# Two-layer encoder trunk on 8 cores: the second embedding product moved into the last LayerNorm, and one weight split moved forward

### Which function is being tuned?

```python
for i in range(2):                       # D_MODEL 1024, SEQ 1024, fp32
    h = retention_mixer(x, ...) if i == 0 else swa_sink_mixer(x, ...)
    x = layer_norm(alpha * x + h, ln_mix_g[i], ln_mix_b[i])
    x = layer_norm(alpha * x + square(relu(x @ mlp_w1[i])) @ mlp_w2[i], ln_ffn_g[i], ln_ffn_b[i])
    gate = sigmoid(x @ ple_w_gate[i])                # 1024 x 1024
    x = x + gate * (p[i] @ ple_w_proj[i])            # p[i]: 1024 x 256, ple_w_proj[i]: 256 x 1024

# inside retention_mixer
q, k, v, g = split(x @ w_in)                         # g: 2048 wide, the retention gate
scores = einsum('bnihd,bnjhd->bnhij', qc, kc) * decay
y = silu(g) * head_layer_norm(o, gn_g);  h = y @ w_out
```

### What was edited?

- `ple_w1` becomes a direct chunk and moves in the load order from ahead of the first layer's gate to ahead of the last gate. The jobs `ple1` move to the last LayerNorm, in place of `keep_busy`, as four raw fp32 products; ScalarE's copies of the results move with them. The split of p[1] (`pw1`) goes.
- The fifth chunk of the retention gate is split during the scores: on ScalarE after the seventh of eight score tiles, on VectorE ahead of the low parts of the last two.

```diff
-    return chunk[0] in ("w_o", "ple_w0", "gate0", "swa_kv", ...
+    return chunk[0] in ("w_o", "ple_w0", "gate0", "ple_w1", "swa_kv", ...
 # load order
     plan += [("down0", c) for c in range(4 * KT)]
-    plan += [("ple_w1", c) for c in range(2)]
     plan += [("gate0", m) for m in range(KT)]
...
+    plan += [("ple_w1", c) for c in range(2)]
     plan += [("gate1", c) for c in range(2 * KT // 2)]
 # TensorE
             def ple1(c):
                 b = bank(("ple1", c))
-                w_form(b, 1, lambda k: own(pw1, k)).then_inc(bank_full[b], 1)
+                w_direct(b, lambda k: p_raw1[:, k, :], True, True).then_inc(bank_full[b], 1)
...
             unscaled("gate0", 1)
-            for c in range(2):
-                ple1(c)
             for m in range(FIRST, KT):
...
-            keep_busy(("x3_turn", 0), 15, idt)
+            for c in range(2):
+                ple1(c)
             turned_ahead("x3_turn", QUARTERS)
 # ScalarE
-                    if pair == 0 and t in (JT // 2, JT - 3):
+                    if pair == 0 and t in (JT // 2, JT - 3, JT - 2):
-                        split(AHEAD[NTH["w_g", 0] + (t > JT // 2)])
+                        split(AHEAD[NTH["w_g", 0] + (t > JT // 2) + (t > JT - 3)])
...
-                if m < 2:
-                    ple1(m)
...
             root(1)
-            turned("x3_turn", range(QUARTERS))
+            ple1(0)
+            turned("x3_turn", range(2))
+            ple1(1)
+            turned("x3_turn", range(2, QUARTERS))
 # VectorE
                     dv.tensor_tensor(halves(decayed[:, t % 2]), ps[:, b, 0:2 * WIN], halves(masks[:, n % MASK_SLOTS]),
                                      ALU.mult).then_inc(free(job), 1)
+                    if pair == 0 and t == JT - 1:
+                        split(AHEAD[NTH["w_g", 0] + 2])
                     if t > 0:
                         lo(t - 1)
```

More of the change, by code:

```diff
@@ L86, in direct @@
 def direct(chunk):
-    return chunk[0] in ("w_o", "ple_w0", "gate0", "swa_kv", "swa_o", "gate1") or (chunk[0] == "up0" and chunk[1] < FIRST)
+    return chunk[0] in ("w_o", "ple_w0", "gate0", "ple_w1", "swa_kv", "swa_o", "gate1") or (chunk[0] == "up0" and chunk[1] < FIRST)
 def chunk_plan():
@@ L154, in job_plan @@
     jobs += [("gate0", m) for m in range(FIRST)] + [(name, 1) for name in norm_jobs]
-    jobs += [("ple1", c) for c in range(2)] + [("gate0", m) for m in range(FIRST, KT)]
+    jobs += [("gate0", m) for m in range(FIRST, KT)]
     jobs += [("kv", c) for c in range(2)] + [("swa_q", 0), ("v_turn",)]
@@ L170, in job_plan @@
             jobs += [("h_turn", j - 1)]
+    jobs += [("ple1", c) for c in range(2)]
     jobs += [("x3_turn", 0), ("x3_turn", 1), ("gate1", 0), ("x3_turn", 2), ("x3_turn", 3), ("gate1", 1), ("gate1", 2)]
@@ L192, in bank_plan @@
             b = BANKS - 2 + job[1]
-        elif job[0] in ("ple0", "ple1"):
-            b = place[(("stat", "stat_sq")[job[1] % 2], 0 if job[0] == "ple0" else 1)][0]
+        elif job[0] == "ple0":
+            b = place[("stat", "stat_sq")[job[1] % 2], 0][0]
         else:
@@ L199, in bank_plan @@
                 turn += turn % 2
-            ring = BANKS - 2 if job in (("swa_q", 1), ("q_turn", 1)) or job[0] in ("up1", "h_turn", "logits", "p_turn", "heads", "x2_turn", "x3_turn") else BANKS
+            ring = BANKS - 2 if job in (("swa_q", 1), ("q_turn", 1)) or job[0] in ("up1", "h_turn", "logits", "p_turn", "heads", "x2_turn", "x3_turn", "ple1") else BANKS
             b = turn % ring
@@ L228, in last_chunk @@
         return NTH["down0", 4 * i + 3]
-    if name == "ple1":
-        return NTH["ple_w1", i]
     if name in ("swa_q", "up1"):
@@ L349, in build @@
         p_raw1 = fixed("p_raw1", [P, PLE_T, OWN])
-        p_raw0, pw1 = fixed("p_raw0", [P, PLE_T, WIN]), fixed("pw1", [P, PLE_T, 2, OWN], F32R)
+        p_raw0 = fixed("p_raw0", [P, PLE_T, WIN])
         idt = fixed("idt", [P, P])
@@ L453, in build @@
         xp_done, xp_sq = sem("xp_done"), sem("xp_sq")
-        p_hi, p_lo = sem("p_hi"), sem("p_lo")
         ln_sums, ln_var, ln_sd, ln_rstd, ln_z, x_hi, x_res, x_lo = (
@@ L914, in y_ready @@
                     pe.wait_ge(y_done, h + 1)
-            pe.wait_ge(p_lo, 1)
+            pe.wait_ge(const_in, 16 * CONSTS)
             own_heads = (RET_HEADS - 1) * DV_T
@@ L1230, in _ @@
                     act.wait_ge(const_in, 16 * CONSTS)
-                    act.activation(pw1[:, :, 0, :], p_raw1[:], ACT.Copy).then_inc(p_hi, 1)
             def scores(pair):
@@ L1390, in _ @@
             for m in range(KT):
-                split(min(AHEAD[last_chunk(("down0", m))], NTH["ple_w1", 1]))
+                split(min(AHEAD[last_chunk(("down0", m))], NTH["down0", 4 * KT - 1]))
                 if m > 0:
@@ L1620, in _ @@
                     dv.sem_inc(free(("rows",)), 1)
-            dv.wait_ge(p_hi, 1)
-            dv.tensor_tensor(pw1[:, :, 1, :], p_raw1[:], pw1[:, :, 0, :].bitcast(F32), ALU.subtract).then_inc(p_lo, 1)
+            dv.wait_ge(const_in, 16 * CONSTS)
             dv.tensor_scalar(neg_sink[:], sink[:], -1.0, None, ALU.mult).then_inc(const_set, 1)
@@ L1923, in _ @@
                 job = ("down0", m)
-                residual(1, job, m, min(AHEAD[last_chunk(job)], NTH["ple_w1", 1]))
+                residual(1, job, m, min(AHEAD[last_chunk(job)], NTH["down0", 4 * KT - 1]))
             norm(1)
```

### Where does the old version spend its time?

How to read it: one execution, slowest core, us unless ns; L and a number is a source line. 1 busy time by engine, 2 the same in 40 slices (tenths; PEclk the granted TensorE clock), 3 DMA queues, 4 the chain that set the end, 5 groups by cost and what they waited for, 6 DMA issues and landing times.

```text
span 670.7 us, 10186 instructions; the slowest of 8 cores (666.7 to 670.7 us)
## 1 busy us (share of the span) xinstructions
PE 658.5 (98%) x3860; PEld 599.9 (89%) x3860; DVE 448.5 (67%) x687; ACT 326.2 (49%) x525; POOL 60.7 (9%) x76
## 2 busy tenths in 40 slices
PE   7999999999999999999999999999999999999998
PEld 6788888999999999999999999999999657888874
DVE  3564443588737786655678888666477767989882
ACT  4422221176625554304367665555255567777642
POOL 0065463400001000000200000000000000000000
PEclk9899999999999999999999999999999999999999
DMA  8924337177632755668984576877567987899980
GB/s 247 312 91 149 104 116 140 51 224 229 226 123 64 252 184 133 214 219 253 296 297 160 190 229 228 237 230 236 169 228 223 325 313 252 282 315 338 330 301 32
DMA packets 40641, 143.21 MB, mean 214 GB/s; under 512 B 4816, under 2 KB 5888, under 8 KB 40592
## 3 DMA queue, kind: packets, MB, share of 16 engines
q1 hardware_dynamic: 38304, 135.55, 62.8%
q0 software_dynamic: 2288, 7.00, 4.2%
HBM read 141.22 MB, written 1.31 MB: 213 GB/s over the span
## 4 chain that ended last, share of the span: by engine, by line
PE 91%; DVE 4%; DMA 2%; issue 1%; ACT 1%; POOL 1%; SPq 0%; DVEq 0%; ACTq 0%
PE ps L722 22%; PE ps L697 12%; PE ps L726 10%; PE ps L739 5%; PE ps L743 5%; PE ps L742 5%; PE ps L824 4%; PE ps L829 4%; PE ps L828 4%; PE ps L871 3%; PE ps L875 3%; PE ps L874 3%; PE ps L752 3%; DMA raw<-in_x_feat 2%; PE ps L855 2%
## 5 line engine op out<-in xcount | busy, mean ns | idle before, releaser
L1560 DVE TENSOR_TENSOR wl<-raw,wh 128x1024 fp32r<-128x1024 f32 x112 | 138.5, 1250 | 32.7 <-ACT wh L1196 31.9
L1196 ACT ACTIVATE wh<-raw 128x1024 fp32r<-128x1024 f32 x112 | 117.0, 1055 | 87.2 <-PE ps L722 70.5
L722 PE MATMUL ps<-xw,wh 128*128 128x384 f32 x376 | 108.0, 360 | 1.4 <-DVE wl L1560 1.4
L726 PE MATMUL ps<-xw,wl 128*128 128x192 f32 x376 | 94.2, 250 | 0.0
L722 PEld LDWEIGHTS ps<-xw,wh 128*128 128x128 f32 x376 | 70.5, 188 | 1.7 <-issue 1.6
L726 PEld LDWEIGHTS ps<-xw,wl 128*128 128x128 f32 x376 | 71.8, 191 | 0.2
L722 PE MATMUL ps<-h,wh 128*128 128x384 f32 x216 | 62.4, 361 | 0.0
L726 PE MATMUL ps<-h,wl 128*128 128x192 f32 x216 | 54.5, 252 | 0.0
L824 PE MATMUL ps<-xs,wh 128*128 128x512 f32 x126 | 51.0, 404 | 3.1 <-DVE xs L1560 2.7
L829 PE MATMUL ps<-xs,wl 128*128 128x512 f32 x126 | 50.2, 399 | 0.0
L828 PE MATMUL ps<-xs,wh 128*128 128x512 f32 x126 | 50.2, 398 | 0.0
(11 more groups left out here) (348 smaller groups left out, 1494.4 us busy)
## 6 DMA issues: line engine op xcount, KB each, us to landing
raw<-in_down SPq DMA_DIRECT2D x41, 512.0 KB, 4.8
raw<-in_up SPq DMA_DIRECT2D x35, 512.0 KB, 6.5
raw<-in_w_g SPq DMA_DIRECT2D x16, 512.0 KB, 4.6
raw<-in_x_tok SPq DMA_DIRECT2D x16, 512.0 KB, 4.9
raw<-in_w_v SPq DMA_DIRECT2D x16, 512.0 KB, 4.5
raw_window<-in_up SPq DMA_DIRECT2D x9, 512.0 KB, 6.2
raw_window<-in_down SPq DMA_DIRECT2D x9, 512.0 KB, 8.6
raw<-in_w_q SPq DMA_DIRECT2D x8, 512.0 KB, 6.4
```

The lines of the kernel that those rows point to most:

```text
L722: first = pe.matmul(ps[:, b, 0:2 * WIN], wh[s][:, w], x, start=k == 0, stop=False)
L726: mm = pe.matmul(ps[:, b, WIN:2 * WIN], wl[s][:, w], x[:, 0], start=False, stop=k == chunks * KT - 1)
L1196: act.activation(wh[slot][:], raw[r][:], ACT.Copy).then_inc(raw_hi, 1)
L1560: dv.tensor_tensor(lo, src, hi.bitcast(F32), ALU.subtract).then_inc(raw_lo, 1)
```

### What were the times without the change?

| what | value |
|---|---|
| time, median of 3 runs | 672.6 us (671.67 to 729.38) |
| profiled execution, own time | 672.44 us |
| its span, slowest core | 670.7 us |
| spans of the 8 cores | 666.7 to 670.7 us |
| TensorE (PE) busy | 658.5 us, 98% |
| VectorE (DVE) busy | 448.5 us, 67% |
| ScalarE (ACT) busy | 326.2 us, 49% |
| chain that ended last | PE 91%, DVE 4%, DMA 2% |

### Faster or slower?

New time over old: 0.9971, so close to no change.

The changed kernel takes 671.41 us (median of 19 runs, 669.42 upward) against 673.52 us for the kernel before on the same chips; the ratio is 0.9971, with a 95% interval of 0.996 to 0.9983. The gain is real and small, about 2 us; 3.2 us were forecast.

The account below looks back on a forecast made before the run. TensorE, busy for 98% of the span, was taken to bound the kernel. From 672.6 us, gains of 2.7 and 0.7 us and a loss of 0.2 us gave 669.4 us, range 667.8 to 671.4 us.

Parts of the forecast that it names:

- Sum: 672.6 - 2.7 + 0.2 - 0.7 = 669.4 us: Whole kernel: starting time, less gate-stage gain of 2.7 us, plus last LayerNorm loss of 0.2, less retention gate gain of 0.7.
- The embedding product between the gate jobs: First layer's gate: twelve split products occupy 2.9 us with nothing hidden there; removing them was booked as 2.7 us gained.
- The last LayerNorm loses 0.2 us: Last LayerNorm: four raw fp32 products replace dummies, ending 0.2 to 0.3 us past the transpose's possible start; loss 0.2 us.
- The retention gate gains 0.7 us: Retention gate: the 1.4 us wait for the fifth chunk's low part goes, 0.7 us of new wait appears.
- The sixth chunk's low part: Retention gate: made at 142.76 us before, it would come about a microsecond later while wanted 1.4 us sooner.
- The strongest way to a slower kernel: Kernel's end: embedding chunks landing some 5 us after the last hidden product idle TensorE, giving about 674.5 us.

### Why was the prediction wrong in its size?

**The cause of the measured outcome.** The change shortens TensorE's queue about as forecast: the mean span of the eight cores fell by 3.3 us when the changed kernel was measured again, 2.55 us with the embedding move alone and 1.1 us with the split alone. But the time of the program is the span of its slowest core and what follows it, and both of these grew with the embedding move. In the repeat the time fell by only 2.4 us: the slowest core lay 0.5 us further above the mean (0.7 us with the move alone), and the time 0.4 us (0.75 us with the move alone) further above the slowest span. The first of these two differences is uncertain by 0.3 us each time; the second is clear of noise. With the split alone neither grew.

**The step that failed** is the last one: "Sum: 672.6 - 2.7 + 0.2 - 0.7 = 669.4 us". It took what TensorE saves on one core for what the program saves, and put the spread of the eight cores and the stretch behind the output at nothing. The forecast 3.2 us is near the 3.3 us by which the mean span fell in the repeat, but in part by luck: two terms were each too pessimistic, by 0.2 and 0.3 us, and a wait that no term had, 0.3 us on the mean of the cores there, made up for about half of that.

- *The embedding product between the gate jobs occupies 2.9 us and 2.7 us of it are gained.* The stage went from 26.2 us to 23.5 us on every core: 2.7 us, right. What the prediction didn't follow is the weights of the next layer. Their loads go out when the gate's first jobs release their slots, 14 us after the gate starts, before and after, while their use came 2.7 us nearer. On the slowest profiled core TensorE waited 3.3 us for the first query half, with a clock of 0.70 in the 5 us behind and 1.5 us more in the stage behind. In the kernel before no core waited there for over 0.4 us; with the move, 0.3 to 3.3 us on 14 of 32 profiled core executions, and with the split alone none. With the query copied ahead of the last two splits the wait was gone on all eight cores, so its cause is shown: a late landing, passed on by the order of the work on ScalarE and VectorE. That this wait is also what sets the slowest core apart is shown in part only. With the query copied first, the slowest core's distance from the mean was 1.45 us instead of 2.21 us, uncertain by 0.4 us. And in the four profiled executions that have the wait, the slowest core owes its place to it in one, in part in two (0.8 of 1.3 us, 1.2 of 3.0 us), and in the fourth it has no such wait but 23.6 us in the first MLP's first jobs, where most cores need 18.1 us. Nor did copying the query first make the kernel faster than the change (0.9963 against 0.9965): the stage behind grew by 1.1 us on every core. Why the landings take longer (medians 4.9 to 6.9 us before, 6.1 to 8.4 us in the repeat) was not tried; the query loads are now issued closer together (on that core the fourth 2.3 us after the first instead of 4.8 us), which would fit.
- *The last LayerNorm loses 0.2 us to the raw products.* It lost under 0.1 us: from the last product on the hidden state to the first transpose 3.65 us against 3.58 us. The four raw products are also needed as work there: with the 15 idle identity products simply left out of the kernel before, the granted clock was 0.88 over the last 19 us of one core, the stretch from the first transpose to TensorE's last product took 16.8 to 18.3 us instead of 15.4 us, and the time rose to 1.0026 of the kernel before.
- *The retention gate gains 0.7 us of its 1.4 us wait, as a new wait of 0.7 us appears.* Undersized: the gain is 1.0 us on the mean of the cores, and on the slowest core 0.2 us of wait stayed. The sixth chunk's low part did not come a microsecond later, but 0.5 us earlier: on core 3 it starts 20.8 us after the scores instead of 21.3 us. VectorE had been idle for 1.1 us ahead of the fifth chunk's low part, and the two chunks no longer follow each other in that queue.
- *The strongest way to a slower kernel, embedding weights that land too late at the end.* It did not happen; TensorE started on them 0.22 us after the start of its last product on the hidden state, without a gap.
- *What no step named: 67 instructions fewer in TensorE's stream.* Before, the last 16 KB packet of instructions came 12 us ahead of the end; after, where it is recorded, it comes 1.0 to 2.3 us behind the end of the span. That the program waits for it there is the reading that fits; the link between the stream's length and the lost time is shown. With 67 idle waits put back at the start of the changed kernel, the time lay 1.74 to 1.86 us above the slowest span in all 12 executions, as before the change, in place of 1.74 to 3.05 us. The ratio was not better for it (0.9967 against 0.9965), as the mean span was 2.4 us below that of the kernel before and not 3.3 us. The Trainium skill's page "Runtime: NRT & Kernel Launch", section "Instruction fetch mechanics", says that an engine's instructions are refilled in 16 KiB blocks of 256 and that a boundary's cost is mostly hidden. The packets here have that size, and 31 of 256 make 7936, close to the 7941 instructions of TensorE (31 packets, 0.51 MB before; 30 and 0.49 MB on the slowest core after, where the last is not recorded). The cost was hidden only while other work stood behind it.

The range, 667.8 to 671.4 us, missed the 671.41 us by 0.01 us, and that is a matter of the level: the kernel before was measured at 673.52 us beside it and not at 672.6 us, and 0.9971 of 672.6 us is 670.6 us. But the forecast ratio, 669.4 to 672.6 or 0.9952, lies outside the measured interval (0.996 to 0.9983) too, so the size is off on its own account; in the repeat (0.995 to 0.998) it lies just inside.

What stays open: in the changed kernel's first profile the first MLP's unscaled jobs (those on the stream ahead of the LayerNorm's scaling, which wait for the up weights) took up to 20.2 us, 19.1 us on the mean of the cores against 18.1 us before. This 0.9 us is as large as what the two parts above took. The padded kernel had it too (19.0 us), the repeat and the kernel with the query copied first, which have both parts of the change as well, had not (18.1 us), and in the kernel before without its dummies one core took 19.0 us. So it is put down to the landing of those executions and not to the change, but these runs don't settle it.

### What carries over to other kernels?

When a product is taken out of TensorE's queue, look not only at the wait behind it but at the loads whose issue is tied to the work ahead of it: they keep their distance from the start and lose it to their use. A copy that TensorE needs should not stand in an in-order queue behind splits of weights that are needed later; but check what is delayed in its stead, which here took the gain back. With eight cores, read the spans of all of them: the mean tells what a change saves, the slowest what it is worth.

### What was not expected of the hardware?

The time minus the slowest core's span was 1.74 to 1.84 us in all 32 executions of the kernel before in one series, and rose to as much as 3.47 us in kernels whose last instruction packet falls behind the output. The position of that packet moved with the length of TensorE's stream: with 7941 instructions it lay 10 to 12 us ahead of the end, with 7881 some 7 to 8 us ahead, and with 7874 it lay 1.0 to 2.3 us behind, where it is recorded at all.

In the kernel before, 27 of 256 core executions had a mean clock of 0.9975 or less, and their span was 670.4 us against 668.1 us for the others. Such a core was the slowest in 41% of the executions. In the profiled execution the slowest core, 1, has such a stretch: a clock of 0.58 from 17 to 21 us, and it starts its scores at 121.4 us where the other seven start at 117.7 to 119.3 us. So a few us at the lower clock, worth about 2.3 us on one of eight cores, are as large as the whole gain of this change. The waits for the query did the same: behind the two longest, 3.3 and 2.1 us, the granted clock fell and the stage behind took 36.0 us, behind the twelve of 0.3 to 1.8 us it took 34.4 to 34.8 us.
